# Last FFN group of a decoder layer: silu issued ahead of the turning transfer, gate product at the head of the next unit

## The diff under test

On ScalarE the cast of the normed rows moves from the end of a unit to the head of the next, and silu is placed between it and the issue of the turning transfer. On VectorE the product of PLE gate and projection (`ple`) moves from the end of a unit to the head of the next, and that of the last unit stands behind the loop. TensorE's, GpSimd's and SyncE's lists are not touched.

```diff
@@ ScalarE, last group
             for u in range(len(LAST)):
-                t = LAST[u - 1] if u else None
-                if t is not None:
-                    turn(e, NT + t)
+                tp = LAST[u - 1] if u else None
+                if tp is not None:
+                    copy_down(e, NT + tp)
                 if u < 4 * NB:
                     silu(NG - 1, u // 4, u % 4)
+                if tp is not None:
+                    turn(e, NT + tp)
                 t = GATE[u]
                 if t is not None:
                     for q in range(2):
...
                     if t + 2 < NT:
                         p_cast(t + 2)
-                if LAST[u] is not None:
-                    copy_down(e, NT + LAST[u])
@@ VectorE, last group
             for u in range(len(LAST)):
-                t_prev = GATE[u]
+                if u and GATE[u - 1] is not None:
+                    ple(GATE[u - 1])
                 if u < 4 * NB:
                     gate_mul(G, u // 4, u % 4)
...
                     norm(e, NT + LAST[u])
-                if t_prev is not None:
-                    ple(t_prev)
+            ple(GATE[-1])
```

## What the kernel has to compute

```python
h = layer_norm(DN_ALPHA * x + mix, ln1_g, ln1_b)
ffn = (silu(h @ w_ffn_gate) * (h @ w_ffn_up)) @ w_ffn_down      # 1024 -> 2816 -> 1024
h = layer_norm(DN_ALPHA * h + ffn, ln2_g, ln2_b)
gate = sigmoid(h @ w_ple_gate + b_ple_gate)
y = h + gate * (p @ w_ple_proj)                                  # p: 256 wide
```

## The kernel as it stood

| what | value |
|---|---|
| time, median of 3 runs | 1165.42 us (1165.2 to 1168.02) |
| profiled execution, slowest core (core 4), span | 1164.1 us |
| spans of the 8 cores | 1155.2 to 1164.1 us |
| TensorE matmul busy | 995.9 us (86%) |
| VectorE busy | 698.1 us (60%) |
| ScalarE busy | 347.6 us (30%) |
| GpSimd busy | 315.8 us (27%) |
| mean granted clock of core 4 | 0.961 |

### Profiler output for the unedited kernel

One profiled execution on the slowest core, in us unless ns is written; L12 is line 12 of the kernel. 1 busy time (PEld: TensorE's weight loads), 2 busy tenths in 40 slices (PEclk: granted clock), 3 DMA queues, 4 the chain that ended last, 5 costly groups with the idle time before them and its releaser, 6 DMA issues.

```text
span 1164.1 us, 17414 instructions; the slowest of 8 cores (1155.2 to 1164.1 us)
## 1 busy us (share of the span) xinstructions
PE 995.9 (86%) x5121; PEld 487.8 (42%) x5220; DVE 698.1 (60%) x1235; ACT 347.6 (30%) x587; POOL 315.8 (27%) x267
## 2 busy tenths in 40 slices
PE   3968677777988986789999998899999998999857
PEld 1534333333534443334445444344454453444433
DVE  0278758778577777688964346453443444676665
ACT  1545444525456463331211111011111111322322
POOL 5425342302443222023244002212012000333334
PEclk9989889989999999899999999899999999999989
DMA  9715252519453452367666201515014000233333
GB/s 295 246 23 154 87 212 73 177 28 209 115 139 88 125 157 83 73 152 166 173 151 209 81 1 51 167 43 176 1 25 143 1 10 9 53 85 95 96 95 96
DMA packets 94588, 126.95 MB, mean 109 GB/s; under 512 B 57632, under 2 KB 63136, under 8 KB 94496
## 3 DMA queue, kind: packets, MB, share of 16 engines
q1 hardware_dynamic: 40608, 112.45, 30.9%
q10 hardware_dynamic: 53888, 13.38, 7.3%
HBM read 94.61 MB, written 17.83 MB: 97 GB/s over the span
## 4 chain that ended last, share of the span: by engine, by line
PE 54%; DVE 18%; issue 8%; ACT 6%; DMA 6%; POOL 4%; ACTq 2%; DVEq 1%; SPq 0%; POOLq 0%
PE psb L1526 12%; PE psb L1517 11%; PE psb L1540 11%; PE psb L552 8%; PE psb L1494 5%; DVE R L1751 2%; DVE st L1686 2%; DMA stage<-w_out 2%; DVE R L1702 2%; POOL rs L1804 2%; ACTq L1618 2%; PE psb L610 2%; ACT hb L1609 2%; DVE Z L982 1%; DMA stage<-wl 1%
## 5 line engine op out<-in xcount | busy, mean ns | idle before, releaser
L1540 PE MATMUL psb<-wds,actb 128*128 128x512 bf16 x729 | 180.2, 384 | 20.8 <-DVE R L1751 11.3
L1740 DVE TENSOR_TENSOR actb<-sgt,psb 128x512 bf16<-128x512 f32 (+2 forms) x110 | 66.7, 606 | 214.0 <-PE psb L1526 175.4
L1517 PE MATMUL psb<-hT,wgs 128*128 128x512 bf16 (+2 forms) x864 | 181.0, 350 | 6.2 <-ACT sgt L1633 5.2
L1526 PE MATMUL psb<-hT,wus 128*128 128x512 bf16 (+2 forms) x870 | 180.0, 349 | 3.2 <-DVE R L1675 2.6
L1633 ACT ACTIVATE sgt<-psb 128x512 f32<-128x512 f32 (+2 forms) x110 | 58.7, 533 | 369.6 <-PE psb L1517 340.0
L1751 DVE TENSOR_TENSOR R<-psb,R 128x512 f32<-128x512 f32 x204 | 136.9, 687 | 38.6 <-PE psb L1540 31.2
L1517 PEld LDWEIGHTS psb<-hT,wgs 128*128 128x128 bf16 x880 | 86.4, 99 | 90.0 <-issue 10.8
L1804 POOL TENSOR_TENSOR rs<-t2a,cm 128x1 f32<-128x1 f32 x34 | 44.2, 1300 | 285.7 <-DVE t2a L1691 285.7
L1526 PEld LDWEIGHTS psb<-hT,wus 128*128 128x128 bf16 x880 | 86.5, 98 | 80.0 <-issue 5.6
L552 PE MATMUL psb<-R,wA 128*128 128x512 bf16 x371 | 95.9, 407 | 25.8 <-POOL wA L231 19.6
L1540 PEld LDWEIGHTS psb<-wds,actb 128*128 128x128 bf16 x748 | 72.7, 99 | 107.6 <-issue 30.8
(11 more groups left out here) (177 smaller groups left out, 1317.5 us busy)
## 6 DMA issues: line engine op xcount, KB each, us to landing
stage<-wl SPq DMA_DIRECT2D x22, 512.0 KB, 5.2
stage<-wd SPq DMA_DIRECT2D x22, 512.0 KB, 5.3
stage<-wg SPq DMA_DIRECT2D x20, 512.0 KB, 5.1
stage<-wu SPq DMA_DIRECT2D x20, 512.0 KB, 5.4
xsl<-xp SPq DMA_DIRECT2D x16, 512.0 KB, 5.4
yp<-R SPq DMA_DIRECT2D x16, 512.0 KB, 2.9
stage<-xT SPq DMA_DIRECT2D x12, 512.0 KB, 6.6
R<-wl SPq DMA_DIRECT2D x10, 512.0 KB, 8.4
```

Of the source, the lines that this page charges most:

```text
L1517: r = e.matmul(ps[B_G][:, 0:n], lhsT=wgs[G % 2][:, k, hs(c)], rhs=hT[:, k, t0:t0 + n], start=(k == 0), stop=(k == 7))
L1526: r = e.matmul(ps[bank][:, 0:n], lhsT=wus[G % 2][:, k, hs(c)], rhs=hT[:, k, t0:t0 + n], start=(k == 0), stop=(k == 7))
L1540: r = e.matmul(ps[B_D[q]][:], lhsT=actb[(G * NB + b) % 2][:, c, hs(t - BTILES[b][0])], rhs=wds[G % 2][:, c, half(q)], start=(c == 0), stop ...
L1740: e.tensor_tensor(out=actb[(G * NB + b) % 2][:, c, 0:n], in0=sgt[m % 2][:, 0:n], in1=ps[u_bank(G, m)][:, 0:n], op=ALU.mult).then_inc(s["ac ...
```

## Timing with the edit

New time over old: 0.9856, so faster.

The changed kernel takes 1149.81 us (median of 4 runs, 1145.18 to 1151.55) where the kernel before took 1165.66 us (median of 4, on the same chip): a ratio of 0.9856, 95% interval 0.9832 to 0.988. That is 15.85 us less; 19 had been forecast. The profiled execution is one of 1151.55 us, span 1150.0 us on its slowest core (core 1). In some executions, of any kernel, the cores of one die show a lower granted clock than the others and the time is longer (up to 1286 us on the chip of the experiments); the ratios leave these executions out.

The account below looks back on a forecast made before the run. A loop through VectorE and ScalarE, not TensorE, was taken to set the pace in this stretch; 17.5 us of TensorE's waits plus about 1.5 of clock, taken as 19, gave 1146.5 us, between 1141.5 and 1152.5.

Parts of the forecast that it names:

- VectorE's edit does nothing: On VectorE, the product moved from a unit's end to the next one's head leaves the instruction stream as it was.
- The size per unit: On ScalarE, silu ahead of the transfer's issue starts 1.40 us earlier; the loop falls from 10.32 to about 8.9 us.
- The ceiling that had been worked out: Products of units 5 to 19 stand behind such a transfer: at most 15 x 1.40 = 21 us gained.
- TensorE becomes the limit: With the VectorE and ScalarE loop shortened, TensorE becomes the limit of the 512- and 384-column units.
- The three waits: TensorE's waits: PLE product loses all 10.0 us, silu about 2 of 5.0, unit 20's down matmuls 5.5 of 8.5.
- The clock: Shorter gaps on TensorE let the clock fall less, worth about 1.5 us more.
- The tail stays: The tail behind unit 19 has no silu and keeps its time.
- The rival that was named: TensorE's gate matmuls already wait for turned rows: 14 units x 0.6 us added, about 1173.8 us; chance of slower 0.01.

## Afterwards

### Why the prediction was nearly right, and where it missed

1146.5 us had been forecast, between 1141.5 and 1152.5; 1149.81 were measured. The path was right, two of its sizes were too small, and one step failed: that nothing changes behind the last silu.

**The main cause.** In the last group a loop through VectorE and ScalarE set the pace: VectorE's product of silu and up, residual add, statistics, norm, ScalarE's cast, the issue of the turning transfer, silu, next product. The issue kept ScalarE for 1.25 us while silu's input was long ready. With silu ahead of it, the stretch of 15 units takes 134.3 us instead of 155.3 (means of 8 cores). With the kernel before altered in nothing but that SyncE issues the transfers, in the old order, the stretch takes nearly the same, 134.1 us.

**That VectorE's edit does nothing: right.** VectorE's instructions stand in the same order in both traces.

**The size per unit, forecast 1.40 us: too small.** From the start of the cast to that of silu it went from 2.59 to 0.96 us, 1.63 us less: the transfer's issue also waits for the cast to be complete, and silu doesn't. In the 512-column units the loop fell from 10.42 to 8.78 us, where 8.9 had been forecast. The ceiling that had been worked out, 15 units x 1.40 = 21 us, agrees with the 21.0 measured only by chance: 15 x 1.63 would be 24.5, and TensorE's own work took the rest.

**That TensorE becomes the limit: right.** On core 4 it is busy in all of 66 us out of 66 in the middle of the stretch, and taking the cast out of the loop as well saved nothing in the units behind the opening. The forecast was for the units of 512 and 384 columns; in those of 256 TensorE doesn't wait either (8.22 us a unit), though the products there come 8.30 us apart, so the loop is still a little longer. The three waits that had been forecast on core 4: the one for the PLE product from 10.0 to 0 (forecast 0), that for silu from 5.0 to 2.7 us (forecast 2 less), that ahead of the down matmuls of unit 20 from 8.5 to 2.1 us (forecast 5.5 less). That is 18.7 us against 17.5.

**The clock, forecast 1.5 us.** On core 4 before, TensorE was granted 0.84 in the mean from 976 to 998 us, at half speed (1.2 GHz) behind the opening wait of 4.32 us, and from the gate matmuls of unit 6 to those of unit 7 it took 12.3 us (in this row of the windows view the granted clock is the column ahead of the last two):

```profile
976.00:998.00 22.00, 17.58 (x70) 7.33 (x70) 12.82 (x20) 3.79 (x5) 2.91 (x2) 0.84 0.13 25
```

After the change the wait was 2.7 us; on three cores the clock stayed at 2.4 GHz (9.93 us), on five it fell all the same (11.4 us). Before, this unit took 11.6 to 12.3 us on the 8 cores. From core to core 0.2 to 2.3 us came from there, 1.2 in the mean.

**"The tail stays": wrong.** This is the step that failed. From the last product to the end it took 33.2 us before and 36.0 after. A 16 KB instruction fetch now falls 0.5 to 0.8 us into the issue of the last turning transfer on every core, and that issue took 1.9 to 2.6 us instead of 1.23 to 1.95; before, the fetch did so on one core, and on the others it came close to the start of the issue or not at all. On seven cores the store of tile 14 then ran ahead of the transfer's last packets, which were out 4.2 to 4.8 us behind the start of the issue instead of 2.6 to 2.9. On core 4 the matmuls that need the rows began 5.10 us after the start of the issue instead of 3.43; in the mean of the cores that is 1.8 us more. Behind waits of 3.1 to 3.6 us six of the eight cores then had half-speed matmuls, 1.2 us more in the mean. The windows of core 4 before and after, from those matmuls on, show the granted clock at 1.00 and at 0.77:

```profile
1153.00:1161.00 8.00, 4.91 (x22) 2.08 (x22) 2.01 (x4) 1.20 (x2) 4.92 (x4) 1.00 0.28 112
```

```profile
1130.50:1138.00 7.50, 6.59 (x22) 2.51 (x22) 0.93 (x2) 1.19 (x2) 2.62 (x3) 0.77 0.18 72
```

With that one transfer issued by SyncE, so that the store stands behind it, the fetch fell into the issue as before and the tail took 33.9 us in the mean. The order of ScalarE's list alone doesn't make the tail long: with silu ahead of the cast as well, the fetch came at most 0.3 us into the issue, the store didn't get ahead and the tail took 31.7 us. Why the fetch meets the issue where it does, and of which engine's list it is a part, stays open.

**The sum.** Middle -21.0, tail +2.8, the stretch ahead of the product of unit 4 +1.8, which nothing in the change explains, make -16.4 us in the mean core; the slowest core gave -15.85. The forecast of -19 had the gain of the middle 2 us too small and left the other two terms out; the errors are of opposite sign, so part of the nearness of the total is luck. The rival that was named, TensorE waiting for the turned rows, didn't occur in the middle (no such wait on any of the 8 cores), but in the tail that wait grew from 1.60 to 3.07 us on core 4, where it hadn't been looked for.

The page "Perfetto Trace Analysis" of the Trainium skill, section on the lifecycle of a HWDGE DMA instruction, says that such an instruction is shown while descriptors are generated, and that the engine is free for its next one only behind it. The trace of the kernel before agrees: silu began 0.16 us after the issue of 1.25 us ended. "DMA: Bandwidth & Descriptors", section Issuing engines are not separate DMA queues, says that issuing from several engines saves only the sequencer's time, usually small beside the transfer. Here that time, 1.25 us in each of 15 units and the gaps around it, was all that issuing from SyncE saved, and it was worth 21 us, since it stood in the loop that set the pace.

### What to carry to other kernels

Issuing a DMA is work in the order of the engine that issues it, here 1.25 us each, though the profile doesn't count it as busy; look at what stands behind it in that engine's list, and put what is already ready ahead of it. An exchange of this kind gains only until the next engine is the limit: add up that engine's own work per unit (here TensorE's: 9.93, 9.07 and 8.22 us) before multiplying the saving by the number of units. And a stretch without any moved instruction isn't safe: when all ahead of it shifts, fetches and stores meet other transfers, so the last transfer, for which TensorE has to wait, wants no store behind it that can overtake.

### What the runs showed of the hardware

- An instruction fetch of 16 KB that came 0.5 to 0.8 us into the issue of the last turning transfer stretched that issue from 1.23 or 1.25 us to 1.9 to 2.6, on 8 of 8 cores of the changed kernel, and its data packets nearly stopped for about 0.4 to 1.2 us. It did so in units of the kernel before too (2.13 us on core 4 at 1036.56, where the fetch came 0.5 us in), and when SyncE issued the transfer (1.9 to 2.4 us on seven cores). One that came within 0.2 us of the start cost 0 to 0.7 us. One that came 0.9 to 1.3 us in left the issue at 1.23 to 1.33 us, but the transfer landed 3.9 to 4.6 us behind its start instead of 3.1. The place alone doesn't decide: in the kernel with silu ahead of the cast three fetches that came 0.72 us in left the issue at 1.25 us.
- When a store of 512 KB began as the transfer's data ended, the transfer's last 32 packets, of 4 bytes each, came 0.9 to 1.2 us later, behind 94 to 128 of the store's 128 packets, on 7 of 8 cores. Where they had begun by 2.7 us (core 5), none of the store's went ahead.
- After waits of much the same length TensorE's clock fell on some cores and not on others: behind 3.29 us in the tail core 0 kept a granted clock of 1.00, behind 3.07 core 4 had 0.77; behind the opening wait of 2.7 us three cores kept it and five lost it; behind the wait of 2.1 us ahead of the down matmuls of unit 20 core 0 kept it and seven lost it. What decides was not tried.
- ScalarE's silu started 0.1 us ahead of the end of the cast before it, in the same list; the transfer's issue, which waits for the cast by a semaphore, started 0.12 us behind its end.
